# HGRN heads: the forget gate, its logarithm and its scan moved into the head before, and the decays to the chunk ends formed on ScalarE

### What is the reference?

```python
def hgrn2_mixer(u, w_in, lower_bound, out_gain, w_out):
    ...
    q, f, i, g = jnp.split(proj, [HGRN_QK_WIDTH, 2 * HGRN_QK_WIDTH, 2 * HGRN_QK_WIDTH + HGRN_V_WIDTH], axis=-1)
    lb = lower_bound.astype(jnp.float32)
    forget = lb + (1.0 - lb) * jax.nn.sigmoid(f.astype(jnp.float32))
    key = 1.0 - forget
    log_f = jnp.log(forget)
    query = jax.nn.silu(q.astype(jnp.float32))
    ...
    def chunk_step(state, inp):
        qc, kc, vc, gc = inp
        b = jnp.cumsum(gc, axis=2)
        o_inter = jnp.einsum('bhck,bhkv->bhcv', qc * jnp.exp(b), state)
        diff = b[:, :, :, None, :] - b[:, :, None, :, :]
        decay = jnp.exp(jnp.where(causal, diff, -jnp.inf))
        scores = jnp.einsum('bhtk,bhsk,bhtsk->bhts', qc, kc, decay)
        o_intra = jnp.einsum('bhts,bhsv->bhtv', scores, vc)
        b_last = b[:, :, -1, :]
        k_to_end = kc * jnp.exp(b_last[:, :, None, :] - b)
        new_state = jnp.exp(b_last)[..., None] * state + jnp.einsum('bhck,bhcv->bhkv', k_to_end, vc)
        return new_state, o_inter + o_intra
    ...
    o = rmsnorm(o, out_gain)
    o = o * jax.nn.silu(g.astype(jnp.float32)).reshape(B, S, H, V)
    return o.reshape(B, S, H * V).astype(u.dtype) @ w_out
```

### What was edited?

The next head's forget gate, key, logarithm and scans leave the gathering of scores and go to the end of the head before; the sigmoids and the logarithm now stand in PSUM banks. The exponents of the first two levels come two steps earlier. The decays to the chunk ends, a subtraction on VectorE and an exponential before, become three exponentials on ScalarE with a scale of -1 and a bias. The odd chunks are turned where the scores are gathered and where the state decays are formed, and TensorE reads both in order. Both operands of each exponent are read from `bcum` in SBUF.

```diff
...
-        def by_time(c):
-            at = slot(c) * C
-            return slice(at + C - 1, at - 1, -1) if c % 2 else slice(at, at + C)
...
-        def chunk_ends(v):
-            return steps(v, C - 1, [C + 1, 2], [C, 2])
+        def turned(v):
+            return steps(v, 3 * C - 1, [C, 2], [-1, C])
+        def chunks(v):
+            return v.rearrange("p (g t) -> p g t", g=2)
+        ENDS = (C - 1, 2 * C - 1, 2 * C)
...
                     t = slice(c * C, (c + 1) * C)
-                    m = nc.tensor.matmul(ps[:, 7, t], values(c), sc[:, by_time(c)], start=c == 0, stop=False)
+                    m = nc.tensor.matmul(ps[:, 7, t], values(c), sc[:, slot_at(c)], start=c == 0, stop=False)
                 for c in range(1, NCH):
                     t = slice(c * C, (c + 1) * C)
-                    m = nc.tensor.matmul(ps[:, 7, t], stv[rows, c], dv[rows, L_STATE, by_time(c)], start=False,
+                    m = nc.tensor.matmul(ps[:, 7, t], stv[rows, c], dv[rows, L_STATE, slot_at(c)], start=False,
                                          stop=c == NCH - 1)
                 m.then_inc(s["o_ps"], 1)
...
                 if lo == 0:
-                    pe.wait_ge(s[("raw_q", "raw_f")[k]], HEADS_H)
+                    if k == 0:
+                        pe.wait_ge(s["query"], HEADS_H)
+                    else:
+                        pe.wait_ge(s["dec_in"], 8 * HEADS_H)
                 unit("hgrn_out", k, hid, k, n=DC - 1, ready=lambda c: pe.wait_ge(s["o_lo"], c + 2), part=(lo, hi))
...
                 if not isinstance(head, int):
+                    pe.wait_ge(s["dec_in"], cnt(nxt, 8, 8))
                     hgrn_project(nxt2, 0)
                 elif more:
                     hgrn_out(0, 0, 3)
...
                 if not isinstance(head, int):
+                    pe.wait_ge(s["query"], cnt(nxt, 1, 1))
                     hgrn_project(nxt2, 1)
                 elif last:
                     hgrn_out(1, 3, 4)
...
+            def hgrn_decay_exps(head, part):
+                lo, hi, ready = ((5, 7, 3), (3, 5, 5), (0, 3, 8))[part]
+                act.wait_ge(s["dec_in"], cnt(head, 8, ready))
+                nc.scalar.activation(dec[:, lo:hi], dec[:, lo:hi], ACT.Exp).then_inc(s["dec_out"], 1)
+            def hgrn_end_exps(head):
+                act.wait_ge(s["cum"], cnt(head, 1, 1))
+                for k, end in enumerate(ENDS):
+                    t = slice(k * C, (k + 1) * C)
+                    m = nc.scalar.activation(dec[:, L_END, t], bcum[:, t], ACT.Exp, scale=-1.0, bias=bcum[:, end:end + 1])
+                m.then_inc(s["dec_out"], 1)
+            def hgrn_state_exps(head):
+                act.wait_ge(s["cum"], cnt(head, 1, 1))
+                nc.scalar.activation(dec[:, L_STATE, 0:2 * C], bcum[:, 0:2 * C], ACT.Exp)
+                nc.scalar.activation(chunks(dec[:, L_STATE, 2 * C:4 * C]), turned(bcum), ACT.Exp).then_inc(s["dec_out"], 1)
+                act.wait_ge(s["dec_out"], cnt(head, 5, 5))
+                nc.scalar.copy(chd, dec[:, L_STATE, C - 1:T:C]).then_inc(s["chunk_decay"], 1)
...
-            def output_rstd(head, r):
+            def output_rstd(head, r, beside=lambda: None):
...
                 nc.scalar.activation(r, ps[:, 6], ACT.Ln, scale=1.0 / P, bias=eps[:, 0:1]).then_inc(s["o_rstd"], 1)
+                beside()
                 act.wait_ge(s["o_rstd"], cnt(head, 2, 3))
                 nc.scalar.activation(r, r, ACT.Exp, scale=-0.5).then_inc(s["o_rstd"], 1)
...
-            def hgrn_gate_sigmoids(head):
-                hgrn_sigmoid(head, "raw_f", sf_, sf_, "sig_f")
-                hgrn_sigmoid(head, "raw_q", qry[(head if isinstance(head, int) else head[1]) % 2], sq_, "sig_q")
-            def hgrn_log(head):
+            def hgrn_log(head, dst):
                 act.wait_ge(s["forget"], cnt(head, 1, 1))
-                nc.scalar.activation(lf, fg, ACT.Ln).then_inc(s["log_f"], 1)
+                nc.scalar.activation(dst, fg, ACT.Ln).then_inc(s["log_f"], 1)
...
             hgrn_sigmoid(0, "raw_q", qry[0], sq_, "sig_q")
-            hgrn_log(0)
+            hgrn_log(0, lf)
             hi("hgrn", 4)
-            decay_exps(0, dec, 0)
+            hgrn_decay_exps(0, 0)
             hi("hgrn", 5)
-            decay_exps(0, dec, 1)
-            decay_exps(0, dec, 2)
-            decay_exps(0, dec, 3)
-            state_exps(0, bcum, dec, chd, chunk_ends(dec[:, L_STATE]))
+            hgrn_decay_exps(0, 1)
+            hgrn_decay_exps(0, 2)
+            hgrn_end_exps(0)
+            hgrn_state_exps(0)
             hi("hgrn", 6)
+            hgrn_sigmoid(1, "raw_f", sf_, ps[:, 1], "sig_f")
+            hgrn_log(1, ps[:, 1])
             hi("hgrn", 7)
...
                 if more:
-                    hgrn_gate_sigmoids(nxt)
+                    hgrn_sigmoid(nxt, "raw_q", qry[(nxt if isinstance(nxt, int) else nxt[1]) % 2], ps[:, 0], "sig_q")
                 hgrn_sigmoid(head, "raw_g", sgl, sg_, "sig_g")
-                if more:
-                    hgrn_log(nxt)
                 act.wait_ge(s["vt_ps"], cnt(head, 1, 1))
                 nc.scalar.copy(vT, ps[:, 6 if more else 3].rearrange("p (c t) -> p c t", c=NCH)).then_inc(s["vt_ready"], 1)
                 if not more:
                     output_rstd(head - 1, ors)
                     output_hi(head - 1)
                 if more:
-                    decay_exps(nxt, dec, 0)
-                    decay_exps(nxt, dec, 1)
+                    hgrn_decay_exps(nxt, 0)
+                    hgrn_decay_exps(nxt, 1)
                 act.wait_ge(s["kt_ps"], cnt(head, 1, 1))
                 nc.scalar.copy(kT[:, 0:3], ps[:, 6, 0:3 * C].rearrange("p (c t) -> p c t", c=3)).then_inc(s["kt_ready"], 1)
                 if more:
                     hi(*hgrn_unit(nxt2, 0)) if not isinstance(head, int) else hi("hgrn_out", 0)
-                    decay_exps(nxt, dec, 2)
+                    hgrn_decay_exps(nxt, 2)
+                    hgrn_end_exps(nxt)
                     hi(*hgrn_unit(nxt2, 1)) if not isinstance(head, int) else hi("hgrn_out", 1)
-                    decay_exps(nxt, dec, 3)
                 output_square(head, osq)
                 if more:
-                    state_exps(nxt, bcum, dec, chd, chunk_ends(dec[:, L_STATE]))
+                    hgrn_state_exps(nxt)
                 if not isinstance(head, int):
                     hi(*hgrn_unit(nxt2, 2))
+                    hgrn_sigmoid(nxt2, "raw_f", sf_, ps[:, 1], "sig_f")
+                    output_rstd(head, ors, beside=lambda: hgrn_log(nxt2, ps[:, 1]))
+                    hi(*hgrn_unit(nxt2, 3))
+                    output_hi(head)
                 if not more:
                     output_hi(head)
-                if head != HEADS_H - 2:
                     output_rstd(head, ors)
-                if not isinstance(head, int):
-                    output_hi(head)
-                    hi(*hgrn_unit(nxt2, 3))
...
                             pool.wait_ge(s["chunk_decay"], cnt(it, 1, 1))
+                        if packed:
+                            both = slice(0, (3, 2)[n - 7] * C)
+                            m = nc.gpsimd.tensor_tensor(dv[:, l, both], dv[:, l, both], (k_, q_)[n - 7][:, both], ALU.mult)
+                            if n == 8:
+                                odd = chunks(dv[:, l, 2 * C:4 * C])
+                                m = nc.gpsimd.tensor_tensor(odd, odd, turned(q_), ALU.mult)
+                            m.then_inc(s["x_ready"], 1)
+                            continue
                         nc.gpsimd.tensor_tensor(dv[:, l], dv[:, l], (k_, q_)[n - 7], ALU.mult).then_inc(s["x_ready"], 1)
                         continue
                     if packed:
...
-            def cumulate_slots(it, b, log_decay):
+            def cumulate_slots(head, log_decay):
                 forward, back = slice(0, 2 * C), slice(4 * C - 1, 2 * C - 1, -1)
-                nc.vector.tensor_tensor_scan(b[:, forward], reset[:, forward], log_decay[:, forward], 0.0, ALU.mult, ALU.add)
-                nc.vector.tensor_tensor_scan(b[:, back], reset[:, forward], log_decay[:, back], 0.0, ALU.mult, ALU.add
+                m = nc.vector.tensor_tensor_scan(bcum[:, forward], reset[:, forward], log_decay[:, forward], 0.0,
+                                                 ALU.mult, ALU.add)
+                m.then_inc(s["dec_in"], 1)
+                nc.vector.tensor_tensor_scan(bcum[:, back], reset[:, forward], log_decay[:, back], 0.0, ALU.mult, ALU.add
                                              ).then_inc(s["cum"], 1)
-                dve.wait_ge(s["cum"], cnt(it, 1, 1))
-            def packed_exponents(b, dv, l):
-                nc.vector.tensor_tensor(key_cols(dv[:, l], l), key_ref(b, l), key_side(b, l), ALU.subtract)
-                nc.vector.tensor_tensor(query_cols(dv[:, l], l), query_side(b, l), query_ref(b, l), ALU.subtract
+                dve.wait_ge(s["cum"], cnt(head, 1, 1))
+            def packed_exponents(l, whole):
```

(62 more changed lines are left out.)

### Where does the old version spend its time?

How to read it: one execution, slowest core, us unless ns; L and a number is a source line. 1 busy time by engine, 2 the same in 40 slices (tenths; PEclk the granted TensorE clock), 3 DMA queues, 4 the chain that set the end, 5 groups by cost and what they waited for, 6 DMA issues and landing times. The chain is left out here.

```text
span 2186.2 us, 27888 instructions
## 1 busy us (share of the span) xinstructions
PE 2132.2 (98%) x10234; PEld 1754.6 (80%) x10234; DVE 1037.5 (47%) x1499; ACT 852.2 (39%) x1210; POOL 1168.1 (53%) x635
## 2 busy tenths in 40 slices
PE   8899999999999999999999999999999999999997
PEld 6687778888888988888888888788767888888886
DVE  7756775422434037764431446464784344422433
ACT  7565654322333234444221233364664233322222
POOL 5768655554554464545554555483124555554552
PEclk9999999999999999999999999999999999999999
DMA  6212122332332332223332332323102223332331
GB/s 211 58 58 67 58 63 92 96 116 78 96 116 76 97 97 68 68 79 102 98 113 83 97 111 82 127 70 97 62 27 68 97 92 91 97 115 79 96 116 65
DMA packets 52966, 195.63 MB, mean 89 GB/s; under 512 B 6784, under 2 KB 7568, under 8 KB 52496
## 3 DMA queue, kind: packets, MB, share of 16 engines
q1 hardware_dynamic: 50688, 185.18, 27.4%
q10 hardware_dynamic: 2192, 9.29, 1.1%
HBM read 190.25 MB, written 4.19 MB: 89 GB/s over the span
## 5 line engine op out<-in xcount | busy, mean ns | idle before, releaser
L1667 POOL TENSOR_TENSOR w_split<-ring,w_split 128x1024 fp32r<-128x1024 f32 (+3 forms) x327 | 842.2, 2576 | 819.4 <-ACT w_split L1171 819.3
L1171 ACT CAST w_split<-ring 128x1024 fp32r<-128x1024 f32 (+3 forms) x327 | 356.3, 1089 | 996.6 <-PE ps L475 865.9
L473 PE MATMUL ps<-u_split,w_split 128*128 128x512 f32 x1768 | 706.3, 400 | 10.7 <-DVE u_split L1886 10.5
L474 PE MATMUL ps<-u_split,w_split 128*128 128x512 f32 x1768 | 690.9, 391 | 0.0
L475 PE MATMUL ps<-u_split,w_split 128*128 128x512 f32 x1768 | 690.7, 391 | 0.0
L473 PEld LDWEIGHTS ps<-u_split,w_split 128*128 128x128 f32 x1768 | 333.7, 189 | 88.5 <-issue 17.1
L475 PEld LDWEIGHTS ps<-u_split,w_split 128*128 128x128 f32 x1768 | 333.2, 188 | 70.3
L474 PEld LDWEIGHTS ps<-u_split,w_split 128*128 128x128 f32 x1768 | 333.9, 189 | 69.1 <-issue 3.1
L473 PE MATMUL ps<-hid,w_split 128*128 128x512 f32 x648 | 254.6, 393 | 4.2 <-DVE arena L2207 2.8
L474 PE MATMUL ps<-hid,w_split 128*128 128x512 f32 x648 | 253.4, 391 | 0.0
L475 PE MATMUL ps<-hid,w_split 128*128 128x512 f32 x648 | 253.2, 391 | 0.0
(11 more groups left out here) (325 smaller groups left out, 2563.2 us busy)
## 6 DMA issues: line engine op xcount, KB each, us to landing
ring<-in_w_hgrn SPq DMA_DIRECT2D x32, 512.0 KB, 3.6
ring<-in_w_attn_qk SPq DMA_DIRECT2D x24, 512.0 KB, 3.5
ring<-in_w_merge SPq DMA_DIRECT2D x24, 512.0 KB, 3.6
ring<-in_w_gu0a SPq DMA_DIRECT2D x22, 512.0 KB, 3.5
ring<-in_w_gu0b SPq DMA_DIRECT2D x22, 512.0 KB, 3.6
ring<-in_w_gu1a SPq DMA_DIRECT2D x22, 512.0 KB, 3.6
ring<-in_w_gu1b SPq DMA_DIRECT2D x22, 512.0 KB, 3.6
ring<-in_w_gu2a SPq DMA_DIRECT2D x22, 512.0 KB, 3.5
```

Of the source, the lines that this page charges most:

```text
L473: nc.tensor.matmul(ps[:, bank], ws[:, 0, r, w], act[:, 0, c], start=c == 0, stop=False)
L474: nc.tensor.matmul(ps[:, bank], ws[:, 0, r, w], act[:, 1, c], start=False, stop=False)
L1171: nc.scalar.copy(ws[:, 0, slot, 0:w], ring[:, r, 0:w]).then_inc(s["w_hi"], 1)
L1667: nc.gpsimd.tensor_tensor(ws[:, 1, slot, 0:w], ring[:, r, 0:w], ws[:, 0, slot, 0:w].bitcast(F32), ALU.subtract).then_inc(s["w_lo"], 1)
```

### How long did it take before?

| | |
|---|---|
| median of three runs | 2187.55 us |
| profiled execution, and its span | 2188.0 us, 2186.2 us |
| busy TensorE, its weight loads | 2132.2 us (98%), 1754.6 us (80%) |
| busy VectorE, ScalarE, GpSimd | 1037.5 us, 852.2 us, 1168.1 us |
| from 40 to 360 us, VectorE: exponents of keys L2039, of queries L2040 | 28.3 us (mean 566 ns), 35.3 us (692 ns) |
| masked copies L2065 | 29.3 us (523 ns) |
| scans L2032, L2033 | 783 ns, 816 ns in the mean |
| forget gate L2136, key L2138, query L2140 | 1013 ns, 487 ns, 771 ns in the mean |
| exponents of the ends L2045 | 19.3 us (2410 ns) |
| GpSimd: products L1725, L1726, weight split L1667 | 895 ns, 839 ns, 2411 ns in the mean |

### What was predicted before the run?

TensorE was taken as the bound in the HGRN heads; roughly halving its wait for the state chain, with part of the low clock, was to win 8 us in all, giving 2179 us, range 2164 to 2193.

### Did it help?

New time over old: 1.009, so slower.

The kernel after takes 2206.81 us in the median of four runs (2205.32 to 2207.68), against 2186.99 us for the kernel before on the same chip: a ratio of 1.009, 95% interval 1.0072 to 1.0107. It is slower by 19.8 us, where 2179 us was forecast. The profiled execution has a span of 2205.0 us.

A forecast was written before the change was run, and what follows sets the result against it.

The forecast's parts named there:

- TensorE as the bound, and the prize of some 24 us: HGRN heads: TensorE nearly gapless; removing its wait for the state chain wins at most 11.5 us, plus about 12 us of clock.
- About 4 us less of gates and scans per head: VectorE, first scores to chain end: forget gate 1.18 and 1.03 us, key 0.49 us, two scans 1.6 us leave.
- 0.7 us for the halved copies: VectorE, per head: halves of seven masked copies and of the diagonal add an estimated 0.7 us.
- 0.5 us for the late start: VectorE's longer tail, with two waits for ScalarE, may start the gathering of scores about 0.5 us later.
- 2 to 3 us given back to GpSimd: VectorE, per head: four to six more of fourteen exponents meet GpSimd, 0.96 us each instead of 0.42, costing 2 to 3 us.
- shrink by 0.5 to 1 us: VectorE's stream per head: net shortening of some 0.5 to 1 us, roughly halving TensorE's wait for the state chain.
- The slow way that the prediction named: All exponents meet GpSimd's products and weight splits: stream about 1 us longer per head, some 2196 us; slower given 0.16.

### Why was the prediction wrong?

**The main cause.** The change made the kernel 19.8 us slower because VectorE's exponents, subtractions whose operands both lie in SBUF, wait until GpSimd has finished the instruction that it is in, and in seven of the eight heads the change moved two of the fourteen beside a weight split of GpSimd that lasts 2.4 to 2.6 us. They took 2.61 and 2.57 us, in the kernel before 0.42 and 0.95 us, on the path to the state chain (the updates of the chunk states on VectorE) on which TensorE's output products wait. With one operand of the exponents taken from PSUM, by a copy that ScalarE makes, and nothing else reordered, the kernel took 2156.64 us instead of 2206.81 us. With GpSimd's weight splits made in quarters it took 2187.44 us, the time before. With only the first four exponents of a head put back at their old step it took 2168.18 us, and in six of the seven heads none of the fourteen took more than 0.98 us; so the earlier start had put both beside the splits.

In what follows, the stream is VectorE's work in one head from the first scores to the end of the state chain, and the tail is what it does for the next head behind that.

**TensorE as the bound, and the prize of some 24 us: right.** The prediction said that only TensorE's wait for the state chain, and the low clock behind it, could be won in this stage. With the exponents freed from GpSimd that wait vanished, the clock of the stage went from 0.95 to 1.00, and the kernel ran 32 us below the 2188.59 us of before on that chip, somewhat more than the 24 us.

**About 4 us less of gates and scans per head: right in kind.** With the first exponents back at their old step, and the gates and scans in the tail as the change has them, the stream took 15.0 us against 17.3 us before.

**0.7 us for the halved copies, 0.5 us for the late start: 0.4 and 0.5 us.** The prediction added these to the stream for the masked copies made in halves and for the longer tail. The 112 halves of the masked copies took 31.2 us against 29.3 us for 56 whole ones, 0.24 us a head, and the halved diagonal adds 0.14 us. The gathering of scores begins 1.59 us after the products of the first scores (128.90 against 127.31), before the change 1.10 us (120.84 against 119.74): 0.5 us later, as forecast. Neither is where the loss lies.

**2 to 3 us given back to GpSimd: the step that failed.** The prediction let four to six more of a head's fourteen exponents meet GpSimd, at 0.96 us in place of 0.42 us. The count was right: in the head whose scores come at 128.90 us in the trace after, nine take more than 0.6 us, in a head of the kernel before five. The price was wrong. 0.96 us is the price beside one of GpSimd's products, an instruction of about 0.9 us; the price is the rest of whichever instruction GpSimd is in, and a weight split lasts 2.4 us. The two exponents beside weight splits took 3.8 us more than the same two before, and the sum had no term for them; the other twelve took 1.9 us more, near the 2 to 3 us. Together the fourteen take 12.9 us of the stream (4.0 + 3.0 + 3.0 + 2.9), against 7.2 us before (2.7 + 3.2 + 1.3): 5.7 us more, not 2 to 3. Against the 4 us that left, the stream grew by 2.4 us where it was to shrink by 0.5 to 1 us. That shrinkage was also added up loosely: the prediction's own terms, 4.3 us out and 0.7, 2 to 3 and 0.5 us in, leave 0.1 to 1.1 us. The page before held the clue: the exponents of the ends, 512 columns with both operands in SBUF, took 2.41 us in the mean, and the query's product of the same size 0.77 us. The difference was not the size of the work but a weight split waited out, as the timeline of the kernel before shows, VectorE's line and below it GpSimd's (start us, duration us):

```profile
138.03 2.58 DVE L2045 TENSOR_TENSOR arena<-arena 128x512 f32<-128x512 f32 x1
...
137.69 2.36 POOL L1667 TENSOR_TENSOR w_split<-ring,w_split 128x1024 fp32r<-128x1024 f32 x1
```

It stood until the split ended at 140.05 us and took half a microsecond more. The slow way that the prediction named, all exponents meeting GpSimd's products and weight splits, was this one, but priced at 1 us a head and 2196 us.

**A wait that it did not see.** The second four exponents of a head, which the waiting makes late, hold up ScalarE, whose copy of the transposed keys stands behind their exponential, and TensorE waits 11.0 us for that copy. It is no second cause: with the copy moved ahead, the wait for the state chain took its time over, 36.2 us of waiting against 34.8 us, and the kernel did not become faster, 2213.84 us.

The sum closes: the waits for chain and copied keys are 34.8 us after (20.4 + 3.4 + 11.0) and 15.1 us before (11.5 + 2.0 + 1.6), 19.7 us more, at the same mean clock of 0.95 from 90 to 340 us. The 3.4 and 2.0 us are one more wait of the output products in each kernel, for which the profile names no engine. The kernel became slower by 19.8 us.

### What carries over to other kernels?

An instruction of VectorE that the trace shows at several lengths for one shape may be waiting inside its duration. Lay GpSimd's timeline beside it: if it ends a fixed time after GpSimd's instruction does, price it by the longest instruction of GpSimd that it can meet, not by the mean of its line. Then take one operand from PSUM (here 50 us less than the kernel after), cut GpSimd's long instructions (19 us less), or place the work where GpSimd is waiting (39 us less); moving the exponents earlier without one of these was a loss.

### What did the runs show of the hardware?

VectorE's exponents wait for GpSimd by whole instructions: one that meets a split of 1024 columns ends 0.27 to 0.29 us after it and takes up to 2.62 us, and when the same split is made in four, it takes 0.95 to 0.96 us. The Trainium skill states this in "SBUF — State Buffer", sections "SBUF: two separate sides" and "Who interferes with whom": a VectorE instruction with two inputs in SBUF contends with a GpSimd instruction that reads SBUF, and whoever comes second blocks until the other's whole instruction is done. The traces here agree, with 2.61 us beside a split, and 0.42 us with one operand in PSUM beside GpSimd's products.

An instruction with one input in SBUF waited too. In the kernel with the first exponents at their old step, the key (`tensor_scalar`, 0.43 us when GpSimd is idle) met a weight split; VectorE's timeline, and below it GpSimd's:

```profile
145.09 1.80 DVE L2171 TENSOR_SCALAR arena<-arena 128x512 f32<-128x512 f32 x1
...
144.20 2.40 POOL L1691 TENSOR_TENSOR w_split<-ring,w_split 128x1024 fp32r<-128x1024 f32 x1
```

It ends at 146.89 us, 0.29 us after the split's 146.60. The section "Who interferes with whom" of that page of the Trainium skill lists `tensor_scalar` among the operations that can enter a two-port mode and then contend with GpSimd, which fits; in which mode it ran, and what its waiting cost, no run here shows.

The length of a wait alone does not tell whether the clock falls behind it. Below are the three microseconds behind one wait of the output products for the state chain: busy us of each engine, granted clock, DMA. The kernel before (behind 1.93 us of waiting):

```profile
138.20:141.20 3.00, 2.96 (x15) 2.97 (x15) 3.00 (x2) 1.96 (x3) 3.00 (x3) 0.54 0.33 135
```

With the weight splits in quarters (1.80 us):

```profile
138.20:141.20 3.00, 2.98 (x20) 2.78 (x21) 0.61 (x2) 3.00 (x8) 3.00 (x6) 1.00 0.32 130
```

Two heads of the kernel after (3.41 and 3.38 us):

```profile
148.70:151.70 3.00, 2.96 (x14) 2.96 (x15) 0.51 (x1) 2.27 (x5) 2.46 (x4) 0.50 0.00 0
186.70:189.70 3.00, 3.00 (x20) 2.77 (x21) 0.61 (x2) 3.00 (x8) 2.53 (x4) 1.00 0.00 0
```

With the transposed keys copied first, so that two waits of a head became one (5.17 us):

```profile
185.60:188.60 3.00, 3.00 (x15) 3.00 (x15) 0.47 (x1) 2.23 (x5) 2.51 (x4) 0.50 0.00 0
```

In the kernel before the clock was 0.52 to 0.61 behind six of seven such waits of 1.9 to 2.0 us, and 1.00 behind the first. With the splits in quarters it was 1.00 behind all six of up to 1.80 us and 0.62 behind the seventh, of 3.37 us. In the kernel after, behind seven waits of 3.4 us, it was 0.50 to 0.74 five times and 1.00 twice. With the keys copied first it was 0.50 to 0.53 behind all seven of 5.2 us. The eight output products behind the wait take 1.15 us at 1.00, the level of 2.4 GHz, and 2.07 us at 0.50, the level of 1.2 GHz. Why the clock held in the one head and not in the other was not tried.
